# Softmax ratio as a one-input operation, and an even split of the long steps' weights between VectorE and GpSimd

## What was changed

Two lines of attention differ. In a long step whose second next step is long too, VectorE takes 512 of the 1024 columns of the weights, where it took 448, and GpSimd 512 where it took 576. The ratio of every step is computed by an instruction with one tensor input (the sum) and two scalar operands, one per partition, where one scalar and two tensor inputs were used.

```diff
-            return {(1, 1): 448, (1, 0): 768, (0, 0): 256, (0, 1): 128}[(int(long_now), int(long_next))]
+            return {(1, 1): 512, (1, 0): 768, (0, 0): 256, (0, 1): 128}[(int(long_now), int(long_next))]
...
-                dve.scalar_tensor_tensor(out=ratio[:, n % 4:n % 4 + 1], in0=sums[:, n % 5, 0:1],
-                                         scalar=rsum[:, n % 24, 1:2], in1=neglam[:], op0=ALU.mult, op1=ALU.mult
-                                         ).then_inc(rr_done, 1)
+                dve.tensor_scalar(ratio[:, n % 4:n % 4 + 1], sums[:, n % 5, 0:1], rsum[:, n % 24, 1:2], neglam[:, 0:1],
+                                  ALU.mult, ALU.mult).then_inc(rr_done, 1)
```

## What the kernel has to compute

```python
bias = tbl[t5_bucket(kpos[None, :] - qpos[:, None])]
s = jnp.einsum('bqhcd,bkhcd->bhcqk', qblk, kf) + bias[None, :, None]
pr = jax.nn.softmax(s, axis=-1)
w = pr[:, :, 0] - lam * pr[:, :, 1]
return jnp.einsum('bhqk,bkhe->bqhe', w, vf)
```

## Where the time went without the edit

| | |
|---|---|
| time, median of 3 runs | 1017.54 us (1017.15 to 1017.86) |
| the profiled execution, its own time | 1017.48 us |
| its span in the trace | 1015.7 us |
| busy, share of the span: PE | 986.6 us, 97% |
| DVE | 676.8 us, 67% |
| ACT | 637.7 us, 63% |
| POOL | 483.8 us, 48% |
| mean granted TensorE clock | 0.998 of full speed |
| chain that ended last, by engine | PE 73%, DVE 15%, issue 7% |
| the largest lines of that chain | DVE L1925 10%; five of TensorE's 6% each; DVE L1934 2% |

### Its profile

One profiled execution on the slowest core, in us unless ns is written; L12 is line 12 of the kernel. 1 busy time (PEld: TensorE's weight loads), 2 busy tenths in 40 slices (PEclk: granted clock), 3 DMA queues, 4 the chain that ended last, 5 costly groups with the idle time before them and its releaser, 6 DMA issues.

```text
span 1015.7 us, 15666 instructions
## 1 busy us (share of the span) xinstructions
PE 986.6 (97%) x5714; PEld 781.4 (77%) x5714; DVE 676.8 (67%) x1122; ACT 637.7 (63%) x1051; POOL 483.8 (48%) x396
## 2 busy tenths in 40 slices
PE   8999999999999999999999999999998999999996
PEld 7867777777788888878777777777777888888885
DVE  5745958493583350479999999999958664444444
ACT  6748485845642131569999999999947553444442
POOL 1163243626557550155677677666641116554451
PEclk9999999999999999999999999999999999999999
DMA  9751543323255536849878478353258672122222
GB/s 341 274 153 37 176 150 104 120 83 134 63 168 166 168 101 181 242 127 220 222 205 201 106 200 208 84 156 126 60 178 306 211 260 94 56 80 91 76 76 80
DMA packets 107308, 154.55 MB, mean 152 GB/s; under 512 B 10328, under 2 KB 69592, under 8 KB 107096
## 3 DMA queue, kind: packets, MB, share of 16 engines
q1 hardware_dynamic: 107088, 153.55, 50.2%
q10 hardware_dynamic: 144, 0.00, 0.0%
HBM read 104.17 MB, written 46.20 MB: 148 GB/s over the span
## 4 chain that ended last, share of the span: by engine, by line
PE 73%; DVE 15%; issue 7%; DMA 2%; ACT 2%; SPq 1%; POOL 0%; DVEq 0%; ACTq 0%; POOLq 0%
DVE E_ L1925 10%; PE b_ps L2234 6%; PE b_ps L2372 6%; PE b_ps L2374 6%; PE b_ps L2373 6%; PE b_ps L2236 6%; PE b_ps L2235 6%; PE o_ps L2429 3%; PE s_ps L2385 3%; PE w_ps L2346 3%; PE uT_ps L2309 2%; PE left_ps L2563 2%; PE left_ps L2560 2%; PE left_ps L2562 2%; DVE ratio L1934 2%
## 5 line engine op out<-in xcount | busy, mean ns | idle before, releaser
L1925 DVE CUSTOM_DVE_ANT_0 E_<-s_ps,bias 128x1024 f32<-128x1024 f32 (+1 forms) x184 | 188.2, 1057 | 10.0 <-PE s_ps L2385 9.8
L1398 ACT ACTIVATE E_<-E_,nmax 128x1024 f32<-128x1024 f32 (+1 forms) x184 | 186.5, 1018 | 13.2 <-DVE nmax L1925 13.2
L1097 POOL TENSOR_TENSOR E_<-E_,ratio 128x576 f32<-128x576 f32 (+3 forms) x92 | 84.7, 920 | 92.6 <-DVE E_ L1941 92.6
L1100 POOL TENSOR_TENSOR E_<-E_ 128x576 f32<-128x576 f32 (+3 forms) x92 | 103.7, 1127 | 7.2
L2236 PE MATMUL b_ps<-u_hi,wA_lo 128*128 128x512 f32 x256 | 99.8, 390 | 0.0
L2385 PE MATMUL s_ps<-KL,QL 128*128 128x512 f32 x256 | 88.6, 430 | 8.2 <-DVE nmax L1925 8.0
L1413 ACT ACTIVATE WT<-w_ps 128x1024 f32<-128x1024 f32 (+1 forms) x96 | 83.5, 870 | 5.9 <-PE w_ps L2346 5.5
L2234 PE MATMUL b_ps<-u_hi,wA_hi 128*128 128x512 f32 x216 | 85.6, 396 | 0.0
L2346 PE MATMUL w_ps<-ident,E_ 128*128 128x128 f32 x624 | 83.5, 273 | 2.1 <-ACT WT L1413 2.0
L2346 PEld LDWEIGHTS w_ps<-ident,E_ 128*128 128x128 f32 x624 | 72.5, 140 | 15.2 <-issue 6.3
L2235 PE MATMUL b_ps<-u_lo,wA_hi 128*128 128x512 f32 x216 | 84.1, 389 | 0.0
(11 more groups left out here) (347 smaller groups left out, 2585.5 us busy)
## 6 DMA issues: line engine op xcount, KB each, us to landing
QL<-qk_t SPq DMA_DIRECT2D x32, 256.0 KB, 7.2
KL<-qk_t SPq DMA_DIRECT2D x32, 256.0 KB, 8.6
bias<-line_d SPq DMA_DIRECT2D x8, 960.0 KB, 11.7
x_sb<-in_x SPq DMA_DIRECT2D x12, 512.0 KB, 9.2
z_ch<-z_stage SPq DMA_DIRECT2D x24, 256.0 KB, 2.4
qk_t<-qh SPq DMA_DIRECT2D x24, 256.0 KB, 2.3
qk_t<-ql SPq DMA_DIRECT2D x24, 256.0 KB, 2.8
mf<-mix_t SPq DMA_DIRECT2D x24, 256.0 KB, 5.3
```

What stands on the lines that cost most here:

```text
L1100: gp.tensor_tensor(one, one, two, ALU.add).then_inc(w_gp, 1)
L1398: act.activation(e, e, ACT.Exp, bias=nmax[:, n % 5, c:c + 1], scale=-1.0, accum_out=sums[:, n % 5, c:c + 1]).then_inc(e_done, 1)
L1925: dve.tensor_tensor_reduce(weights_at(n)[:, c, 0:n_tok], s_ps[:, c, 0:n_tok], b[:, ::-1], -1.0, 3e38, ALU.add, ALU.min, nmax[:, n % 5, c:c ...
```

## Expected

VectorE was taken to bound attention's long steps: 0.2 us less for the ratio, 0.07 us more for columns, 0.14 us per step, 6.6 us over 47. Some 5 us was kept, giving 1012.6 us, range 1008.5 to 1016.8.

## Timing with the edit

Change in run time: +0.15%.

The changed kernel takes 1019.62 us (median of 14 runs, 1017.70 to 1021.11), the kernel before, run beside it, 1018.02 us (14 runs, 1016.81 to 1019.75). The ratio is 1.0015 with a 95% interval of 1.0008 to 1.0021: about 1.5 us slower, where 5 us faster was forecast.

A forecast was written before the change was run, and what follows sets the result against it.

The forecast's parts named there:

- In the long steps VectorE sets the pace, its work without a gap: Long steps of attention: bias passes, reciprocal, ratio and VectorE's weights run without a gap, one step 3.48 us.
- The old ratio, read as held up by GpSimd's sum because it reads two tensors from SBUF: Long step of attention: the one-element ratio takes 0.36 us, ending 0.02 us after GpSimd's sum, because GpSimd holds it up.
- The ratio, with one tensor input, should cost about 0.15 us, so 0.2 us less: Steady long step: the new ratio costs about what the one-element operation with scalars costs, 0.15 us, saving 0.2 us.
- the prediction's own sum over the 47 steps: Long steps with changed split: VectorE's loop falls to about 3.34 us, 0.14 us less per step, 6.6 us over 47.
- 64 more columns on VectorE cost 0.07 us a step: VectorE's weights in a steady long step: 64 times (1.019 - 0.69)/320, or 0.07 us more.
- GpSimd's loop falls by 0.29 us a step: Long step: GpSimd's two operations shrink by a ninth, 0.29 us; with 0.07 us added its loop falls to 3.27 us.
- VectorE's weights read two tensors as well, so they must come after GpSimd's sum: Long step of attention: VectorE's weights also read two tensors, so they too must come after GpSimd's sum; no size given.
- The way to the other side that the prediction named: Ratio held as long, or weights wait instead; 64 columns cost 3 us, about 1020.8 us; slower by over 0.2%: 0.06.

## Review

### Why the prediction was wrong

The main cause: two remedies for one wait. In 23 of the 47 steps whose split changed, VectorE's ratio waited for GpSimd, in all but one of them for its sum and for about 0.13 us. With nothing changed but GpSimd's share cut from 576 to 512 columns (64 columns are left uncombined), that wait was gone from the steady steps, and attention, counted from the first long step's ratio to the last ratio, took 3.30 us less than its 294.13 us; the kernel took 1014.84 us beside 1017.05 us. The new form of the ratio takes the wait away alone (attention 0.95 us shorter, kernel 0.9993 of the time before), and so does the even split alone (0.52 us shorter, 1.0006; neither ratio is clear of 1 by its interval); each pays for it, 0.05 us a step for the form and 0.07 us a step for the 64 columns. Together they take away the same wait once and pay both prices, 0.12 us a step, also in the steps in which there was no wait. Attention grew by 1.50 us and the kernel by the ratio 1.0015 (1.0008 to 1.0021).

Point by point:

- In the long steps VectorE sets the pace, its work without a gap: right. A ratio cheaper by 59 ns, from the changed kernel with one scalar as a constant (lambda is left out), shortened attention by 2.58 us, and with the change the waits of ScalarE and TensorE for VectorE's bias pass grew by 2.1 and 1.3 us.
- The old ratio, read as held up by GpSimd's sum because it reads two tensors from SBUF: right for the step that was shown. With GpSimd's part cut and VectorE's instructions untouched, it fell from 0.35 to 0.22 us. In the steady step the ratio ended 0.02 us after the sum. The Trainium skill, page SBUF — State Buffer, section "Who interferes with whom", states that a VectorE instruction with two SBUF inputs contends with a GpSimd instruction that reads SBUF, that the lock on the ports they share is exclusive, and that issue order decides which one blocks; with at most one SBUF input, outside the modes that use both ports, it does not contend. The trace agrees: the new ratio took 272 to 279 ns in all 96 steps, though it started beside running GpSimd work in 62 of them, where the old one ranged from 219 to 1131 ns.
- The ratio, with one tensor input, should cost about 0.15 us, so 0.2 us less: this is the step that failed, and it failed twice. The price was read from a one-element operation with a single constant (154 ns), while the new ratio reads two scalars per partition and takes 273 ns; with one of them a constant it took 214 ns. A nearer row stood in the trace of the kernel before, the same operation on one element with one scalar per partition and one constant, at 210 ns hardly below the 221 ns of the old ratio's median (group over the whole span):

```profile
L2198 DVE TENSOR_SCALAR mse<-sse 128x1 f32<-128x1 f32 x2 | 0.4, 210 | 0.0
```

And the saving was counted from the held ratio, 0.36 us, in all 47 steps whose split changed; only 23 of them were held. In the other 24 the ratio had been 0.22 us and became dearer by 0.05 us. So the term is not -0.2 us in 47 steps but -0.08 us in 23 and +0.05 us in 24. With these values and 0.07 us a step for the 64 columns the prediction's own sum over the 47 steps gives 2.65 us more instead of 6.6 us less; the trace has 2.30 us more in them (2.81 - 0.51) and 0.80 us less in the others.

- 64 more columns on VectorE cost 0.07 us a step: right, 0.69 to 0.75 us.
- GpSimd's loop falls by 0.29 us a step: it did lose work (1.15 and 1.44 us became 1.04 and 1.30 us, 0.25 us), but this bought nothing beyond the end of the wait; GpSimd then waited 1.04 us instead of 0.82 us for VectorE.
- VectorE's weights read two tensors as well, so they must come after GpSimd's sum: true where the sum lasts long, but in the steady steps the sum was over by the time that they started, so nothing came back there. It came back in the last short step of four heads: in head 2 (counted from 0) the ratio had been held there, 0.64 us, and the weights took 0.35 us; after the change the ratio took 0.27 us and the weights 0.81 us. All short steps together still took 0.70 us less.
- The way to the other side that the prediction named, 64 columns at 0.07 us with nothing gained on the ratio (1020.8 us, 3.3 us more than before), was twice the loss measured, and it rested on the ratio being held as long as before, or on the weights waiting in its place; in the steady steps neither happened. That the kernel did come out slower was thus not for the reason named.

The lines of that last short step of head 2, from VectorE's timeline of the kernel before:

```profile
519.05 0.64 DVE L1934 SCALAR_TENSOR_TENSOR ratio<-sums,rsum,neglam 128x1 f32<-128x1 f32 x1
519.73 0.35 DVE L1941 SCALAR_TENSOR_TENSOR E_<-E_,ratio 128x128 f32<-128x128 f32 x1
```

and from that of the changed kernel:

```profile
519.64 0.27 DVE L1934 TENSOR_SCALAR ratio<-sums,rsum,neglam 128x1 f32<-128x1 f32 x1
519.94 0.81 DVE L1940 SCALAR_TENSOR_TENSOR E_<-E_,ratio 128x128 f32<-128x128 f32 x1
```

Ratio and weights end 1.03 us after the ratio's start before (520.08 us), and 1.11 us after it with the change (520.75 us): the wait went to the next instruction that reads two tensors, and GpSimd's sum itself ended later, 0.97 us after the ratio's start instead of 0.63 us.

What stays open: a split between 448 and 512 columns with the old ratio was not tried. How much of the 1.5 us arises outside attention is not known, since executions differ by more than that there, and how much attention itself scatters is not known either, with one trace of each kernel.

### What to carry to other kernels

Two changes that remove the same wait do not add: price each one's own cost, and count the wait once. Before a duration is taken as the cost of an instruction, look at its shortest, median and longest over all steps; a step picked from the middle of a timeline may be the one that waits. The price of a replacement is read from an instruction with the same kinds of operands, not only the same size.

### What the runs showed of the hardware

- On one element per partition, VectorE's operation on a tensor and two scalars took 273 ns with both scalars read per partition and 214 ns with one of them a constant (another such operation, in the kernel before, took 207 and 214 ns); with a single constant and no second step of arithmetic it took 146 to 154 ns. The form with two tensor inputs and one scalar took 219 to 221 ns when nothing held it up. I had expected the form with fewer tensors to be the cheaper one.
- A VectorE instruction with two SBUF inputs was not held when it started shortly ahead of the end of GpSimd's sum: the old ratio with the split alone started at 534.44 us, the sum ended at 534.53 us, and it took its 0.22 us; the weights with the ratio alone started 0.03 us ahead of the sum's end and took their usual 0.69 us. Started 0.34 us ahead (533.25 and 533.59 us, the kernel before) the ratio was held, and ended 0.02 us after the sum. The same holds for every ratio of the kernel before that started beside running GpSimd work in attention: up to 0.19 us ahead of the end of that work it took its 0.22 us, and from 0.29 us ahead on it ended 0.01 to 0.03 us after that end.
